# Dense down products of a two-layer encoder step: activations stationary, decode rows in column tiles

## The edit

The down product now has the activations stationary. For each prompt tile, 128 tokens of `aT_hi` or `aT_lo` stand and 512 columns of `w_hi` or `w_lo` move, again in three one-pass matmuls. The 32 decode rows are kept in f32 (`aT_dec`) and multiplied by the unsplit weights in the ring, as plain f32 matmuls, four column tiles of 32 with 128 columns each. The result has tokens on the partitions, so VectorE adds it to `xres` out of PSUM; the copies to `yT` and the turns back are gone. A down unit's ring slot is released when TensorE has used it, and no longer when VectorE has split it. The plan of the ring loses its four empty places between the dense block and layer 1. The PSUM jobs and the waits for them follow.

```diff
--- before.py
+++ after.py
@@ -192,7 +192,6 @@
         plan += [("wo", layer, c, h) for c in range(2) for h in range(2)]
         if layer == 0:
             plan += DENSE
-            plan += [None] * (-len(plan) % RING)
     return plan
 
 
@@ -210,10 +209,9 @@
 def ffn_jobs():
 
     jobs = [(m, i) for i in range(DCH) for m in ("gate", "up")]
-    for c in range(2):
-        jobs += [("dn", c, h) for h in range(2)]
-        jobs += [("tz", d) for d in range(4 * c, 4 * c + 4)]
-    return jobs + [None, ("pos",)]
+    jobs += [("dn", 0, t) for t in range(3)]
+    jobs += [("dn", 1, 0), ("dn", 1, 1), None, ("dn", 1, 2)]
+    return jobs + [None, None, ("pos",)]
 
 
 def build(nc, a, out, consts):
@@ -241,6 +239,7 @@
     BANKED = [[(s_[0], l, s_[1], c) for l in range(DEPTH) for s_ in PE_ORDER[l] if s_[0] in IN_BANK and s_[2:] == (c, 0)]
               for c in range(2)]
     FFN_JOBS = ffn_jobs()
+    FFN_TURN = [sum(key is not None for key in FFN_JOBS[n % 4:n + 1:4]) for n in range(len(FFN_JOBS))]
     place = {key: ("small", n) for n, key in enumerate(SMALL)}
     place.update({key: ("bank", n) for b in BANKED for n, key in enumerate(b)})
     place.update({key: ("ffn", n) for n, key in enumerate(FFN_JOBS)})
@@ -361,8 +360,9 @@
         hT_lo = at("hT_lo", HT, [P, KD, TOK], F32R)
         sg = yT
         aa = carve("aa", 2, 2, TOK)
-        aT_hi = carve("aT_hi", FT, TOK, dt=F32R)
-        aT_lo = carve("aT_lo", FT, TOK, dt=F32R)
+        aT_hi = carve("aT_hi", FT, SEQ, dt=F32R)
+        aT_lo = carve("aT_lo", FT, SEQ, dt=F32R)
+        aT_dec = carve("aT_dec", FT, DEC)
 
 
         xg = at("xg", HT, [P, KD, SLOTS])
@@ -537,7 +537,7 @@
                 return small_full, small_out, n % 3, n // 3 + 1, 2 + 2 * (n % 3), 2
             if family == "bank":
                 return bank_full, bank_out, key[3], n + 1, key[3], 1
-            return ffn_full, ffn_out, n % 4, n // 4 + 1, 2 * (n % 4), 2
+            return ffn_full, ffn_out, n % 4, FFN_TURN[n], 2 * (n % 4), 2
 
         def pair(key, rows=P):
 
@@ -616,7 +616,7 @@
             if key[0] != "down":
                 unit_job[n] = key
             elif key[2] == 5:
-                unit_job[n] = ("dn", key[1], 1)
+                unit_job[n] = ("dn", key[1], 2)
             else:
                 down_used[n] = 5 * key[1] + key[2] + 1
         SPLIT_AT = (2, 3, 5)
@@ -669,7 +669,13 @@
             def slot_room(key):
 
                 if key in DENSE:
-                    sp.wait_ge(lo_ready, DENSE.index(key) + 1)
+                    n = DENSE.index(key)
+                    if key[0] != "down":
+                        sp.wait_ge(lo_ready, n + 1)
+                    elif n in down_used:
+                        sp.wait_ge(pair_used, down_used[n])
+                    else:
+                        wait_full(sp, unit_job[n])
                     return
                 kind, l, *rest = key
                 if kind == "uq":
@@ -810,7 +816,7 @@
                     if i >= 2:
                         wait_full(pool, ("titem", l, i - 2))
                     elif l:
-                        wait_full(pool, ("tz", KD - 1))
+                        wait_full(pool, ("dn", 1, 2))
                     if t == 2:
                         pool.wait_ge(loaded_cache, CACHES_IN)
                     own = krc[:, l, :] if t == 2 else kr[0:r, min(t, 2), :]
@@ -927,7 +933,8 @@
                 elif l == 0:
                     act.wait_ge(loaded_x[t], 16)
                 else:
-                    wait_out(act, ("tz", KD - 1))
+                    for c in range(2):
+                        wait_out(act, ("dn", c, t))
                 n = no(ROOTS_X, l, (where, t))
                 if (l, where, t) == (0, "n2", 1):
                     A(scaled1[:, 0:512], xres[:, 1, 0:512], ACT.Square, accum_out=ssx[:, 1:2]).then_inc(sumsq_x, 1)
@@ -1170,28 +1177,15 @@
 
                     def act_high(i):
                         wait_out(act, ("up", i))
-                        A(aT_hi[:, 2 * i:2 * i + 2, :], aa[:, i % 2, :, :], ACT.Copy).then_inc(dense_hi, 1)
-
-                    def down_out(c):
-
-                        for h in range(2):
-                            wait_full(act, ("dn", c, h))
-
-                            if c:
-                                wait_full(act, ("tz", 2 * h + 1))
-                            v = pair(("dn", c, h)).rearrange("p (f c) -> p f c", f=2)[:, :, 0:TOK]
-                            free(A(yT[:, h, :, :], v, ACT.Copy), ("dn", c, h))
+                        A(aT_hi[:, 2 * i:2 * i + 2, :], aa[:, i % 2, :, 0:SEQ], ACT.Copy).then_inc(dense_hi, 1)
 
                     for n in range(DENSE_PAIRS, ND):
                         if n % 2 == 1 and 0 <= n // 2 - 2 < DCH:
                             act_high(n // 2 - 2)
                         if n % 2 == 1 and n // 2 - 1 < DCH:
                             activations(n // 2 - 1)
-                        if n == DENSE.index(("down", 0, 5)) + DENSE_PAIRS:
-                            down_out(0)
                         dense_hi_part(n)
                     A(warm[:, 1:2], warm[:, 0:1], ACT.Sqrt)
-                    down_out(1)
 
 
             act.wait_ge(row_halves, 1)
@@ -1371,13 +1365,19 @@
                     return ins
                 return V.tensor_tensor(dst, u, v, ALU.add)
 
-            def add_rows(key, d):
-
-                wait_full(dve, key)
-                v = pair(key).rearrange("p (t c) -> p t c", c=P)
-                V.tensor_tensor(xres[:, 0:2, d * P:(d + 1) * P], xres[:, 0:2, d * P:(d + 1) * P], v[:, 0:2, :], ALU.add)
-                free(V.tensor_tensor(xres[0:DEC, 2, d * P:(d + 1) * P], xres[0:DEC, 2, d * P:(d + 1) * P],
-                                     v[0:DEC, 2, :], ALU.add), key)
+            def add_rows(c):
+
+                for t in range(3):
+                    key = ("dn", c, t)
+                    wait_full(dve, key)
+                    v, cols = pair(key), xres[0:ROWS[t], t, 512 * c:512 * c + 512]
+                    if t < 2:
+                        free(V.tensor_tensor(cols, cols, v[:, 0:512], ALU.add), key)
+                        continue
+                    for j in range(4):
+                        part = cols[:, P * j:P * j + P]
+                        ins = V.tensor_tensor(part, part, v[DEC * j:DEC * j + DEC, 0:P], ALU.add)
+                    free(ins, key)
 
             def expert_tables():
 
@@ -1658,8 +1658,9 @@
 
                     def act_low(i):
                         dve.wait_ge(dense_hi, i + 1)
-                        V.tensor_tensor(aT_lo[:, 2 * i:2 * i + 2, :], aa[:, i % 2, :, :], aT_hi[:, 2 * i:2 * i + 2, :].bitcast(F32),
-                                        ALU.subtract).then_inc(dense_act, 1)
+                        f = slice(2 * i, 2 * i + 2)
+                        V.tensor_tensor(aT_lo[:, f, :], aa[:, i % 2, :, 0:SEQ], aT_hi[:, f, :].bitcast(F32), ALU.subtract)
+                        V.tensor_copy(aT_dec[:, f, :], aa[:, i % 2, :, SEQ:TOK]).then_inc(dense_act, 1)
 
                     for n in range(DENSE_PAIRS, ND):
                         if n % 2 == 0 and n // 2 - 2 < DCH:
@@ -1667,11 +1668,9 @@
                         if n % 2 == 0 and 0 <= n // 2 - 3 < DCH:
                             act_low(n // 2 - 3)
                         if n == DENSE.index(("down", 0, 5)) + DENSE_PAIRS:
-                            for d in range(4):
-                                add_rows(("tz", d), d)
+                            add_rows(0)
                         dense_lo_part(n)
-                    for d in range(4, KD):
-                        add_rows(("tz", d), d)
+                    add_rows(1)
 
 
             def places(q):
@@ -1874,15 +1873,6 @@
                     ins = tr(v[:, k * P:k * P + rows], src[0:rows, k * P:(k + 1) * P], ident[0:rows, 0:rows])
                 full(ins, key)
 
-            def turn_back(key, src_T, src):
-
-                wait_room(pe, key)
-                wait_out(pe, src)
-                v = pair(key)
-                for t in range(3):
-                    ins = tr(v[0:ROWS[t], t * P:(t + 1) * P], src_T[:, TOFF[t]:TOFF[t] + ROWS[t]], ident)
-                full(ins, key)
-
             for l in range(DEPTH):
                 for step in PE_ORDER[l]:
                     kind, *which = step
@@ -1918,10 +1908,11 @@
                         key = (kind, l, t)
                         wait_room(pe, key)
                         busy(pair(key), WAITING[l].get(step, 0))
-                        wait_out(pe, ("tz", KD - 3))
+                        for u in range(2):
+                            wait_out(pe, ("dn", 0, u))
                         for k in range(KD):
                             if k == 4:
-                                wait_out(pe, ("tz", KD - 1))
+                                wait_out(pe, ("dn", 1, t))
                             ins = tr(pair(key)[:, k * P:(k + 1) * P], xres[:, t, k * P:(k + 1) * P], ident)
                         full(ins, key)
```

(32 more changed lines are left out.)

## What the kernel has to compute

```python
D_MODEL, SEQ, DEC_SEQ, DEPTH, D_FF = 1024, 256, 32, 2, 2816

def swiglu(h, wg, wu, wd):
    g = jnp.einsum('btd,df->btf', h, wg)
    u = jnp.einsum('btd,df->btf', h, wu)
    return jnp.einsum('btf,fd->btd', jax.nn.silu(g) * u, wd)

# per layer l, for prompt rows xp and for decode rows xs alike
    xp = xp + o                                   # attention's rows
    xp = xp + channel_mix(rms_norm(xp, ln_ffn[l]), l, ...)   # l = 0: swiglu; l = 1: top 2 of 8 experts
```

## Where the time went without the edit

| | |
|---|---|
| time, median of 3 | 1217.74 us |
| profiled execution, its own time | 1219.62 us |
| its span | 1217.8 us |
| granted TensorE clock, mean | 0.998 |
| TensorE matmuls busy | 1196.2 us, 98% of the span |
| VectorE / ScalarE / GpSimd busy | 552.8 / 329.3 / 79.0 us |
| read from HBM | 339.65 MB |
| chain that ended last | PE 90%, DMA 4%, DVE 3%, ACT 2% |
| L2263, the down matmuls, on that chain | 6% |

### Profiler output for the unedited kernel

How to read it: one execution, slowest core, us unless ns; L and a number is a source line. 1 busy time by engine, 2 the same in 40 slices (tenths; PEclk the granted TensorE clock), 3 DMA queues, 4 the chain that set the end, 5 groups by cost and what they waited for, 6 DMA issues and landing times.

```text
span 1217.8 us, 24127 instructions
## 1 busy us (share of the span) xinstructions
PE 1196.2 (98%) x10189; PEld 627.6 (52%) x10189; DVE 552.8 (45%) x1027; ACT 329.3 (27%) x602; POOL 79.0 (6%) x175
## 2 busy tenths in 40 slices
PE   8999999999999999999999999999999999999898
PEld 5466599999995466533333333333333333333255
DVE  1666644444414568533433434344264245334334
ACT  2557544333324565411210210200200201201101
POOL 4231000000001102000000000000000100100100
PEclk9999999999999999999999999999999999999999
DMA  9161195444250153699999999999999999999995
GB/s 302 31 165 61 42 304 173 150 163 154 88 173 31 24 117 107 242 410 399 410 388 411 402 395 413 398 400 414 399 402 414 399 399 415 389 411 414 393 410 233
DMA packets 113913, 348.51 MB, mean 286 GB/s; under 512 B 8401, under 2 KB 33841, under 8 KB 103617
## 3 DMA queue, kind: packets, MB, share of 16 engines
q1 hardware_dynamic: 108656, 335.55, 72.9%
q0 software_dynamic: 3648, 10.60, 3.1%
q10 hardware_dynamic: 1552, 1.56, 0.4%
HBM read 339.65 MB, written 8.04 MB: 286 GB/s over the span
## 4 chain that ended last, share of the span: by engine, by line
PE 90%; DMA 4%; DVE 3%; ACT 2%; SPq 0%; issue 0%; DVEq 0%; ACTq 0%
PE ps L2342 35%; PE ps L2349 17%; PE ps L2247 12%; PE ps L1991 8%; PE ps L2263 6%; DMA ring_more<-in_moe_w_gate 2%; DMA ring<-in_w_in 2%; PE ps L2064 1%; PE ps L2072 1%; PE ps L2328 1%; PE ps L2124 1%; PE ps L2139 1%; PE ps L2177 1%; PE ps L2187 1%; PE ps L2004 1%; PE ps L2333 1%
## 5 line engine op out<-in xcount | busy, mean ns | idle before, releaser
L2342 PE MATMUL ps<-ring,xg 128*32 128x512 f32 (+1 forms) x1792 | 203.9, 562 | 0.4 <-DVE xg L1723 0.4
L1774 DVE STREAM_TRANSPOSE am<-act_m 32x256 f32<-32x256 f32 (+1 forms) x288 | 172.5, 599 | 4.7
L2342 PE MATMUL ps<-ring_more,xg 128*32 128x512 f32 (+1 forms) x1280 | 144.6, 554 | 4.2 <-DMA ring_more<-in_moe_w_gate 4.2
L2342 PEld LDWEIGHTS ps<-ring,xg 128*32 128x32 f32 x1792 | 58.8, 110 | 119.7 <-issue 118.9
L1300 DVE TENSOR_TENSOR w_lo<-ring,w_hi 128x2048 fp32r<-128x2048 f32 (+1 forms) x34 | 75.8, 2230 | 96.1 <-ACT w_hi L914 96.1
L1991 PE MATMUL ps<-ring,hT 128*128 128x512 f32 x256 | 115.2, 596 | 0.1
L1759 DVE TENSOR_TENSOR act_m<-act_m,ps 64x512 f32<-64x512 f32 (+1 forms) x24 | 15.2, 635 | 213.3 <-ACT act_m L1239 213.3
L2349 PE MATMUL ps<-ring,xg 128*32 128x512 f32 (+1 forms) x896 | 110.0, 562 | 0.0
L2247 PE MATMUL ps<-hT_hi,w_hi 128*128 128x288 f32 x352 | 104.3, 296 | 0.5 <-DVE hT_lo L1642 0.5
L2247 PE MATMUL ps<-hT_lo,w_hi 128*128 128x288 f32 x352 | 103.8, 295 | 0.0
L2247 PE MATMUL ps<-hT_hi,w_lo 128*128 128x288 f32 x352 | 103.5, 294 | 0.0
(11 more groups left out here) (369 smaller groups left out, 1577.4 us busy)
## 6 DMA issues: line engine op xcount, KB each, us to landing
ring<-in_moe_w_up SPq DMA_DIRECT2D x48, 1024.0 KB, 18.6
ring_more<-in_moe_w_down SPq DMA_DIRECT2D x48, 1024.0 KB, 18.1
ring<-in_moe_w_gate SPq DMA_DIRECT2D x32, 1024.0 KB, 16.5
ring_more<-in_moe_w_gate SPq DMA_DIRECT2D x32, 1024.0 KB, 19.9
ring<-in_moe_w_down SPq DMA_DIRECT2D x32, 1024.0 KB, 16.2
ring_more<-in_moe_w_gate SPq DMA_DIRECT2D x32, 768.0 KB, 19.8
ring<-in_moe_w_up SPq DMA_DIRECT2D x32, 768.0 KB, 14.8
ring_more<-in_moe_w_up SPq DMA_DIRECT2D x16, 1024.0 KB, 17.4
```

Source lines behind the costliest of these rows:

```text
L1774: ins = V.transpose(am[GRAN * q:GRAN * q + GRAN, c % 2, 0:nk, GRAN * g:GRAN * g + GRAN], src)
L2342: ins = mm_(ps[GRAN * s_:GRAN * s_ + GRAN, b, 0:half], x[:, GRAN * g:GRAN * g + GRAN], w[:, half * h:half * h + half], start=(n == 0), sto ...
```

## Expected

It took TensorE, busy 98% of the span, as the bound. The down stage stays about as now at 72.3 us, some 3 us saved are lost to waiting for weights, net +1 us: 1219.0 us, range 1215.5 to 1230.0.

## On the chip

The kernel needs nearly the same time, 0.39% more.

| | before | changed |
|---|---|---|
| time, median of 6 runs | 1217.79 us | 1223.12 us |
| ratio to before, 95% interval | | 1.0039 (1.003 to 1.0049) |
| profiled execution, its own time | 1219.62 us | 1222.68 us |
| its span | 1217.8 us | 1220.8 us |
| granted TensorE clock, mean | 0.998 | 0.996 |

What follows compares the result with a forecast made beforehand.

Steps and rivals of the forecast that it cites:

- the wait: Before layer 1's first latent-key matmul: key up-weights queue behind query up-weights held by the decode matmuls; about 6 us.
- the sum: Whole kernel: the later latent-key start, less a little given back by earlier rows, costs +1 us.
- The down stage: Dense down products: matmuls, decode records and form changes sum to 72.3 us, ending near 365.7, about as now.
- 264 matmuls at 0.23: Dense down products, prompt tiles: one-pass matmuls of 512 columns take 60.7 us.
- 352 decode records at 30 ns: Dense down products, decode rows: records of 128 columns take 10.6 us if time goes with columns.
- 1 us for changes of form: Dense down products: changing between the two matmul forms 24 times adds perhaps 1 us.
- a rival: Dense down products: 512-column matmuls repeat every 0.28 us, stage 13 us longer; no separate chance, slower overall 0.42.
- the +1.3: Layer 1's first latent-key matmul: starts near 371.7 us, 1.3 later than now.
- the 137 ns per 288-column matmul: Old down products: time given per matmul, for 120 ns of columns; used to judge 0.23 us possible for 512 columns.
- without the padding of the ring: Ring before layer 1: condition under which the query up-weights (768 KB) take the last down unit's slot.
- some 3 us of turns and row additions: Behind the dense down products: turns, copies and most row additions leave the path, some 3 us, a gain lost again.

## Afterwards

### Why the prediction had the wait right and its cost too small

**The main cause.** The changed kernel takes 1223.12 us against 1217.79 because the last down units' ring slots are now held until the decode matmuls have read them, and layer 1's key up-weights are loaded behind a load that waits for the last of these slots. TensorE stands idle for 4.0 us and then works at half its clock for about 6 us. With the two key loads moved ahead of that wait and nothing else changed, the kernel took 1217.84 us (ratio to before 0.9999, 0.999 to 1.0008): the whole loss was gone.

**The wait was foreseen, and its length right.** The prediction said that the query up-weights take the last down unit's slot, which the decode matmuls hold to their end, that the key up-weights queue behind them, and that about 6 us pass from the last down matmul to the key product (the first latent-key matmul of layer 1). It took 5.8 us (366.43 to 372.22), of which 5.65 from the first issue (366.44) to the landing (372.09). The Trainium skill, "DMA: Bandwidth & Descriptors", section "Anatomy of one DMA — SWDGE (gpsimd) path", fits one transfer as 2.0 us plus its bytes over 436 GB/s. Taken as one transfer, these 1.31 MB would need 5.0 us by it, an estimate; the fit is for another issue path, and the trace has 0.6 us more.

**What the sum left out was the clock.** It put the loss at +1 us. It let the work behind the wait run at its old durations, but after the idle stretch the granted clock was 0.50, four matmuls took 3.75 us instead of 1.98, and the next eight 4.55 instead of 3.43: 2.9 us. With the idle stretch filled by matmuls that compute nothing used, the clock stayed at 1.00 and the loss over before was 3.0 us instead of 5.3. This term, put at nothing, is the one that failed; it is about half of the measured loss.

**The down stage was sized 1.4 us short.** Forecast were 60.7 us for 264 matmuls at 0.23, 10.6 for 352 decode records at 30 ns and 1 us for changes of form, 72.3 in all. Measured were 73.7 us: 59.9 for the matmuls at 0.227 us in a series, 11.3 for the decode records (31.6 ns each in a full unit), and the other 2.5 at the changes of form. The 1 us for these stood on no row, and it is the term that was too small. The profiled execution of the changed kernel reached this stage 0.9 us ahead of that of the kernel before (292.59 against 293.49 us), because a load of its first weights had landed that much earlier. Counted from the start of the stage the key product began 2.7 us late, and not 1.3. Together with the clock's 2.9 that is the 5.6 us of the trace, near the 5.3 of the medians.

**That the time fell into the stated range is in part luck.** The range reached up to 1230.0 us for a rival: that a 512-column one-pass matmul would repeat every 0.28 us, since others of that form had lasted 468 ns, and make the stage 13 us longer. It did not come; these matmuls last 0.39 us and repeat every 0.227. The account of the wait itself gave 1218.7 us (1217.7 and the +1) to 1219.0 (with the +1.3), and nothing in it led to 1223. The way of the change was left open too: slower and within 0.2% had the same chance, 0.42. A smaller slip is the 137 ns per 288-column matmul: that mean covers a stretch with turns and a wait of 0.6 us in it, and in a series they repeat every 133 ns (264 in 35.21 us).

**The padding was named as a condition, and it isn't one by itself.** The prediction had the wait arise "without the padding of the ring". With the padding put back, the changed kernel took 1233.66 us, since all of layer 1's first loads but one then stood behind the decode matmuls and the key product began at 383.74 us. With the padding left out of the kernel before, it took 1218.17 us, no difference. What counts is the late release: with it and no padding, the kernel of the old products took 1220.74 us, ratio 1.0022 (1.0011 to 1.0032), and 1217.94 us once the key loads were moved ahead.

**Where the expected gain went.** The prediction took some 3 us of turns and row additions off the path. With the key loads moved ahead, the time from the last down matmul to the key product is 2.5 us instead of 4.3, with 0.7 us of it still a wait for weights, so 1.7 us are gained; 1.2 us of these go into the longer down stage (73.7 us against 72.5). The key product started 0.5 us earlier, counted from the start of the stage, than with the old products under the same loads, and the expert stage's first token copy kept that (222.7 us behind the start of the stage against 223.2). In the medians it is 0.1 us, below what those runs resolve, so whether the half microsecond reaches the end of the kernel stays open. The changed kernel's median (1223.12, ratio 1.0039) lies 2.4 us above that of the old products with the same late release and no padding (1220.74, ratio 1.0022). In their profiles 1.7 us of this show behind the wait, counted from the start of the stage; for the rest, the clock may have stayed up in some executions of the kernel with the old products, whose wait is shorter (2.8 us), but that isn't shown execution by execution.

### What to carry to other kernels

When an operand is read from a ring for longer than before, go through the loads that come next in that ring, and through everything that stands behind them on the same in-order queue: small weights that are needed first should be asked for ahead of a wait that isn't theirs. Price an idle stretch of TensorE by the wait and by the slower clock of the work behind it; here the second (2.3 to 2.9 us) cost about as much as the delay of the next product (2.7 us). Before two profiles are compared by their times, look for a point up to which the code is the same, and count from there: here it stood 0.9 us apart. A PSUM result with its rows on the partitions saves turns, but the gain is only what the next wait lets through.

### What the runs showed of the hardware

- In an idle stretch of 4.0 us the granted clock fell to 0.50 near 371.3 us, and it stayed there to about 378.1 us, through 5.9 us of full work, before it came back. An idle stretch of 14.6 us (the padding put back) was followed by about 6 us at half clock as well.
- A wait of 2.8 us in the run with the old products and the late release also brought the clock down in the profiled execution (0.50 from 373 to 376 us, four matmuls in 3.60 us), while in the run with the changed products and the key loads first a wait of 0.7 us did not (1.96 us).
- Plain f32 records of 128 columns in four column tiles ran at 31.6 ns each with the change of form in it, a little above half of the 57 ns at 256 columns: time went nearly with the columns.
- Going back from the decode group to 128 x 128 one-pass matmuls cost about 0.1 us once (0.33 us from start to start instead of 0.227) and, with the change into the group, 0.2 us a unit.
